# Marks for routing by GpSimd and ScalarE in place of VectorE comparisons

### Which function is being tuned?

```python
q = (xb @ w_q).reshape(tb, PEER_HEADS, 2, PEER_D_KEY // 2)
s = jnp.einsum("thmd,mkd->thmk", q, sub_keys).astype(jnp.float32)
s_top, i_top = lax.top_k(s, K)                      # K = 16, 8 heads, 2 halves of 128 keys
cand = (s_top[:, :, 0, :, None] + s_top[:, :, 1, None, :]).reshape(tb, PEER_HEADS, K * K)
cand_idx = (i_top[:, :, 0, :, None] * PEER_N_KEYS + i_top[:, :, 1, None, :]).reshape(tb, PEER_HEADS, K * K)
best, pos = lax.top_k(cand, K)
expert = jnp.take_along_axis(cand_idx, pos, axis=-1)
gate = jax.nn.softmax(best, axis=-1)
...
return h + peer(rmsnorm(h, norm2_gain), peer_w_q, peer_sub_keys, peer_u, peer_v)
```

### What does the change do?

GpSimd subtracts the place from the beginnings (and from the ranks) into `hit`. ScalarE makes marks of the differences in two passes each: relu(1 - relu(x)) for the beginnings, relu(1 - |x|) for the ranks. The numbers are whole, so the results are 1 or 0 as before. `topf` and the two arrays of places (`place`) have two buffers, so that GpSimd may lag a block behind VectorE; the expert numbers are formed at the end of VectorE's block. The last block keeps the comparisons on VectorE.

```diff
--- before.py
+++ after.py
@@ -1701,13 +1701,14 @@
         cut = sb("r_cut", [P, 16, KEYS])
         top = sb("r_top", [P, 16, TOPK])
         topi = sb("r_topi", [P, 16, TOPK], U32)
-        topf = sb("r_topf", [P, 16, TOPK])
+        topf = [sb(f"r_topf{b}", [P, 16, TOPK]) for b in range(2)]
         cand = sb("r_cand", [P, PHEADS, CANDS])
         ccut = sb("r_ccut", [P, PHEADS, CANDS])
         best = sb("r_best", [P, PHEADS, TOPK])
         pos = sb("r_pos", [P, PHEADS, TOPK], U32)
         posi = [sb(f"r_posi{j}", [P, SLOTS], U32) for j in range(2)]
-        posf = [sb(f"r_posf{j}", [P, SLOTS]) for j in range(4)]
+        place = [[sb(f"r_place{b}{j}", [P, SLOTS]) for j in range(2)] for b in range(2)]
+        posf = [sb(f"r_posf{j}", [P, SLOTS]) for j in range(2)]
         rank, begins = sb("r_rank", [P, TOPK]), sb("r_begins", [P, TOPK])
         hit = [sb(f"r_hit{j}", [P, SLOTS, TOPK]) for j in range(2)]
         pick = [sb(f"r_pick{j}", [P, SLOTS]) for j in range(2)]
@@ -1716,7 +1717,7 @@
         hn = [sb(f"r_hn{b}", [P, D]) for b in range(2)]
         sq = sb("r_sq", [P, D])
         g2 = sb("g2", [P, DC])
-        eps = sb("r_eps", [P, 1])
+        eps, one = sb("r_eps", [P, 1]), sb("r_one", [P, 1])
         ms, rt = sb("r_ms", [P, 2]), sb("r_rt", [P, 2])
         gsum = sb("r_gsum", [P, PHEADS])
         pace = sb("r_pace", [P, 32])
@@ -1735,6 +1736,8 @@
         w_in = [sem(f"r_w_in{j}") for j in range(PHEADS // 2)]
         rank_done, q_done, q_copied, sc_done, sc_read = (sem(f"r_{n}") for n in ("rank", "q_done", "q_copied", "sc_done", "sc_read"))
         dve_q, dve_f, pos_done, gate_done = (sem(f"r_{n}") for n in ("dve_q", "dve_f", "pos_done", "gate_done"))
+        pick_taken = sem("r_pick_taken")
+        apart, away = ([sem(f"r_{n}{j}") for j in range(2)] for n in ("apart", "away"))
         marked, folded, pick_done = ([sem(f"r_{n}{j}") for j in range(2)] for n in ("marked", "folded", "pick_done"))
         last_stored = c.software_semaphore("r_last_stored")
         shift_done, exp_done, turned, kept, stored = (sem(f"r_{n}") for n in ("shift_done", "exp_done", "turned", "kept", "stored"))
@@ -1780,14 +1783,20 @@
                 pool.iota(rank[:], pattern=[[1, TOPK]], base=0, channel_multiplier=0,
                           allow_small_or_imprecise_dtypes=True).then_inc(rank_done, 1)
                 pool.wait_ge(rank_done, 1)
+                pool.memset(one[:], 1.0)
                 pool.memset(eps[:], EPS).then_inc(eps_done, 1)
                 for n in range(TB - 1):
 
-                    pool.wait_ge(marked[1], n + 1)
+                    pool.wait_ge(pos_done, n + 1)
+                    for j, against in enumerate((begins, rank)):
+                        if n:
+                            pool.wait_ge(pick_done[j], n)
+                        nc.gpsimd.tensor_tensor(hit[j][:], against[:].unsqueeze(1).broadcast_to([P, SLOTS, TOPK]),
+                                                place[n % 2][j][:].unsqueeze(2).broadcast_to([P, SLOTS, TOPK]), ALU.subtract).then_inc(apart[j], 1)
                     for j, rows in ((0, slice(0, 8)), (1, slice(8, 16))):
                         pool.wait_ge(marked[j], n + 1)
                         h4 = hit[j].rearrange("p (h s) r -> p h s r", h=PHEADS)
-                        nc.gpsimd.tensor_tensor(h4, h4, topf[:, rows, :].unsqueeze(2).broadcast_to([P, PHEADS, TOPK, TOPK]),
+                        nc.gpsimd.tensor_tensor(h4, h4, topf[n % 2][:, rows, :].unsqueeze(2).broadcast_to([P, PHEADS, TOPK, TOPK]),
                                                 ALU.mult).then_inc(folded[j], 1)
                         for fold in range(4):
                             width = TOPK >> (fold + 1)
@@ -1798,6 +1807,7 @@
                             else:
                                 if n:
                                     pool.wait_ge(turned, n)
+                                    pool.wait_ge(pick_taken, min(n, GB))
                                 nc.gpsimd.tensor_tensor(pick[j][:].unsqueeze(2), hit[j][:, :, 0:1], hit[j][:, :, 1:2],
                                                         ALU.add).then_inc(pick_done[j], 1)
 
@@ -1843,6 +1853,15 @@
                 def gates_of(n):
                     act.wait_ge(shift_done, n + 1)
                     nc.scalar.activation(gates[n % 2][:], gates[n % 2][:], ACT.Exp).then_inc(exp_done, 1)
+
+                def marks(n, j):
+
+                    if n == TB - 1:
+                        return
+                    act.wait_ge(apart[j], n + 1)
+                    nc.scalar.activation(hit[j][:], hit[j][:], (ACT.Relu, ACT.Abs)[j]).then_inc(away[j], 1)
+                    act.wait_ge(away[j], n + 1)
+                    nc.scalar.activation(hit[j][:], hit[j][:], ACT.Relu, bias=one[:, 0:1], scale=-1.0).then_inc(marked[j], 1)
 
                 def keep_turned(n):
                     act.wait_ge(turned, n + 1)
@@ -1866,10 +1885,12 @@
                     gates_of(n)
                     if n + 2 < TB:
                         keep_queries(n + 2, 0)
+                    marks(n, 0)
                     if n:
                         keep_turned(n - 1)
                     if n + 2 < TB:
                         keep_queries(n + 2, 1)
+                    marks(n, 1)
                 keep_turned(TB - 1)
 
             @block.tensor
@@ -2049,15 +2070,13 @@
                                                 top[:, 0:8, a0:a0 + an].unsqueeze(3).broadcast_to([P, PHEADS, an, bn]),
                                                 top[:, 8:16, 0:bn].unsqueeze(2).broadcast_to([P, PHEADS, an, bn]), ALU.add)
                     dve.wait_ge(dve_q, n * PER + links[0])
-                    if n:
+                    if n >= 2:
                         for j in range(2):
-                            dve.wait_ge(pick_done[j], n)
-                    if 1 <= n <= GB:
-                        nc.vector.scalar_tensor_tensor(out=expert_tok[:, n - 1, :], in0=pick[1][:], scalar=float(KEYS), in1=pick[0][:],
-                                                       op0=ALU.mult, op1=ALU.add)
-                    nc.vector.tensor_copy(topf[:, 8:16, :], topi[:, 8:16, :])
-                    nc.vector.tensor_copy(topf[:, 0:8, 0:1], topi[:, 0:8, 0:1])
-                    step(nc.vector.scalar_tensor_tensor(out=topf[:, 0:8, 1:TOPK], in0=topi[:, 0:8, 1:TOPK], scalar=1.0,
+                            dve.wait_ge(pick_done[j], n - 1)
+                    top_of, at = topf[n % 2], place[n % 2]
+                    nc.vector.tensor_copy(top_of[:, 8:16, :], topi[:, 8:16, :])
+                    nc.vector.tensor_copy(top_of[:, 0:8, 0:1], topi[:, 0:8, 0:1])
+                    step(nc.vector.scalar_tensor_tensor(out=top_of[:, 0:8, 1:TOPK], in0=topi[:, 0:8, 1:TOPK], scalar=1.0,
                                                         in1=topi[:, 0:8, 0:TOPK - 1], op0=ALU.mult, op1=ALU.subtract))
                     settle()
                     top16(PHEADS, best, pos, cand, ccut, lambda: None, lambda: None)
@@ -2066,7 +2085,7 @@
                     posr = pos.rearrange("p h s -> p (h s)")
                     for j, by in enumerate((7, 3)):
                         nc.vector.tensor_scalar(posi[j][:], posr, by, None, ALU.bitwise_and)
-                    step(nc.vector.tensor_copy(posf[0][:], posr))
+                    step(nc.vector.tensor_copy(at[0][:], posr))
 
 
                     if n >= 2:
@@ -2074,19 +2093,19 @@
                     nc.vector.tensor_tensor(gate[:], best[:], best[:, :, 0:1].broadcast_to([P, PHEADS, TOPK]),
                                             ALU.subtract).then_inc(shift_done, 1)
                     settle()
-                    nc.vector.tensor_tensor(hit[0][:], begins[:].unsqueeze(1).broadcast_to([P, SLOTS, TOPK]),
-                                            posf[0][:].unsqueeze(2).broadcast_to([P, SLOTS, TOPK]), ALU.is_le).then_inc(marked[0], 1)
-                    for j, (below, of) in enumerate(((16, posf[0]), (40, posi[0]), (56, posi[1]))):
-                        ins = nc.vector.scalar_tensor_tensor(out=posf[1 + j][:], in0=posf[0][:], scalar=float(below), in1=of[:],
+                    for to, below, of in ((at[1], 16, at[0]), (posf[0], 40, posi[0]), (posf[1], 56, posi[1])):
+                        ins = nc.vector.scalar_tensor_tensor(out=to[:], in0=at[0][:], scalar=float(below), in1=of[:],
                                                              op0=ALU.is_lt, op1=ALU.mult)
                     step(ins)
                     settle()
-                    step(nc.vector.tensor_tensor(posf[1][:], posf[1][:], posf[2][:], ALU.max))
+                    step(nc.vector.tensor_tensor(at[1][:], at[1][:], posf[0][:], ALU.max))
                     settle()
-                    nc.vector.tensor_tensor(posf[1][:], posf[1][:], posf[3][:], ALU.max).then_inc(pos_done, 1)
-                    dve.wait_ge(pos_done, n + 1)
```

(15 more changed lines are left out.)

### What did one profiled run look like?

One profiled execution on the slowest core, in us unless ns is written; L12 is line 12 of the kernel. 1 busy time (PEld: TensorE's weight loads), 2 busy tenths in 40 slices (PEclk: granted clock), 3 DMA queues, 4 the chain that ended last, 5 costly groups with the idle time before them and its releaser, 6 DMA issues. The chain is left out here.

```text
span 4986.7 us, 67125 instructions
## 1 busy us (share of the span) xinstructions
PE 4502.3 (90%) x22876; PEld 3655.6 (73%) x22876; DVE 3526.6 (71%) x7392; ACT 1507.5 (30%) x2679; POOL 2076.8 (42%) x1767
## 2 busy tenths in 40 slices
PE   7999999478699979988479599999999999999999
PEld 6888888334244458666368498999988899899888
DVE  3000000497488722289999599999999999999999
ACT  3111110266377622122179222222222222222221
POOL 4122210121154401035469455555555555555554
PEclk9999999788799989999789799999999999999999
DMA  4222221200411143211047999999999899999998
GB/s 132 85 85 85 85 73 41 63 32 22 173 56 55 36 180 113 91 35 43 13 138 225 346 338 332 330 341 339 330 337 335 317 337 337 332 338 337 328 337 296
DMA packets 377834, 978.57 MB, mean 196 GB/s; under 512 B 31145, under 2 KB 157385, under 8 KB 377545
## 3 DMA queue, kind: packets, MB, share of 16 engines
q0 software_dynamic: 156416, 575.12, 31.6%
q1 hardware_dynamic: 204320, 391.02, 23.0%
q10 hardware_dynamic: 16976, 11.01, 0.7%
HBM read 858.96 MB, written 116.75 MB: 196 GB/s over the span
## 5 line engine op out<-in xcount | busy, mean ns | idle before, releaser
L2508 PE MATMUL e_ph<-e_x,e_u 128*128 128x384 f32 x6144 | 1212.6, 339 | 28.1 <-DVE e_x L2573 15.9
L2508 PEld LDWEIGHTS e_ph<-e_x,e_u 128*128 128x128 f32 x6144 | 1100.7, 189 | 98.9 <-POOL e_u L2481 16.6
L2530 PE MATMUL e_po<-e_v,e_w 128*128 128x512 f32 x3840 | 990.7, 393 | 48.7 <-DVE e_v L2606 39.2
L2530 PEld LDWEIGHTS e_po<-e_v,e_w 128*128 128x128 f32 x3840 | 712.2, 188 | 166.7 <-DVE e_v L2606 39.6
L2488 POOL DMA_INDIRECT e_row<-in_v_exp,expert_tok x512 | 607.4, 1186 | 481.6 <-DVE e_tok L2633 430.4
L2488 POOL DMA_INDIRECT e_row<-in_u_rows,expert_tok x512 | 589.8, 1152 | 504.8 <-DVE e_row L2622 455.5
L324 PE MATMUL proj_acc<-xn,w_tile 128*128 128x512 f32 (+1 forms) x3456 | 678.8, 358 | 5.2 <-POOL w_tile L354 5.2
L2633 DVE SCALAR_TENSOR_TENSOR e_tok<-e_row,e_slot,e_tok 128x1024 f32<-128x1024 f32 x512 | 656.0, 1287 | 9.7 <-DMA e_tok<-h_tok_dram 9.7
L324 PEld LDWEIGHTS proj_acc<-xn,w_tile 128*128 128x128 f32 x3456 | 575.9, 188 | 108.0 <-POOL w_tile L354 5.4
L2622 DVE SCALAR_TENSOR_TENSOR e_row<-e_row,e_tok 128x1024 f32<-128x1024 f32 x512 | 620.5, 1217 | 0.9 <-DMA e_row<-in_u_rows,expert_tok 0.8
L2453 ACT ACTIVATE e_w<-e_act 128x384 fp32r<-128x384 f32 x256 | 134.7, 526 | 1240.0 <-DVE e_act L2587 1240.0
(11 more groups left out here) (333 smaller groups left out, 6421.3 us busy)
## 6 DMA issues: line engine op xcount, KB each, us to landing
e_u_raw<-in_u_exp SPq DMA_DIRECT2D x128, 512.0 KB, 6.6
e_v_raw<-in_v_exp SPq DMA_DIRECT2D x128, 512.0 KB
e_g<-gates_dram SPq DMA_DIRECT2D x128, 384.0 KB, 6.6
gates_dram<-g_out SPq DMA_DIRECT2D x5, 8192.0 KB, 30.4
feat_dram<-proj_out POOLq DMA_DIRECT2D x50, 640.0 KB, 5.3
w_raw<-in_w_feat SPq DMA_DIRECT2D x50, 512.0 KB, 5.2
raw<-feat_dram SPq DMA_DIRECT2D x22, 640.0 KB, 5.9
mx_gate<-feat_dram SPq DMA_DIRECT2D x16, 640.0 KB, 4.0
```

The costliest lines, as they stand in the source:

```text
L2508: ins = nc.tensor.matmul(ph[q % 2][:, 0:tn], u[b][j][:, kk, :], xs[m][:, kk, t0:t0 + tn], start=(i == 0), stop=(i == 3 * DC - 1))
L2530: ins = nc.tensor.matmul(out, w[b][j][:, blk * P:(blk + 1) * P], v[2 * odd + b][m][:, half * HALF:(half + 1) * HALF], start=(n == 0 and (f ...
```

### How fast was the old version?

| what | us |
| --- | --- |
| median of three runs (4993.69 to 5004.09) | 4999.19 |
| span of the profiled execution, first to last instruction | 4986.7 |
| TensorE busy in the span | 4502.3 |
| VectorE busy in the span | 3526.6 |
| GpSimd busy in the span | 2076.8 |
| ScalarE busy in the span | 1507.5 |

### What was predicted before the run?

In routing, the loop through TensorE, ScalarE and VectorE's short reciprocal sets the period. Terms: +12 for five periods, +1 first, +3 ahead of the last root, -9 behind it (+7), +4 clock: +11 us, 5010 us, range 4997 to 5022.

### What happened to the run time?

The kernel now needs 0.51% more time.

The changed kernel takes 5020.93 us (median of 8 runs, 5010.82 to 5029.57) against 4996.64 us of the kernel before (8 runs): ratio 1.0051, 95% interval 1.0038 to 1.0064, about 25 us slower. The profiled spans, 5024.8 and 4986.7 us, differ by more, but 12.97 us of that lies ahead of the copy of block 2's second queries (2184.15 against 2171.18), almost all in stages that the change does not touch.

The account below looks back on a forecast made before the run.

Parts of the forecast that it names:

- Passes in the loop: In routing, two ScalarE rank-mark passes enter the query loop, 2.0 us each, 4.0 a period, making the period about 40.4 us.
- GpSimd's two subtractions off the path: In routing, GpSimd gains two subtractions of about 4.5 us a block; its work, some 28 us, still fits the period.
- The clock: TensorE in routing idles about 5 us a period, and its lower granted clock after waiting was estimated to cost +4 us.
- VectorE's saving of 9 us behind the last root: In the blocks behind the last root, VectorE keeps its saving from comparisons removed: 2 x 4.58 = -9 us.
- +3 for the passes ahead of the last root: ScalarE's passes ahead of the last root cost about +3 us, after what VectorE was late there.
- The rival: Passes find slack, loop floor stays 36.35 us; six periods save 12 us, tail 9: 4978 us; faster 0.10, same 0.38.
- the first term: ScalarE's rank-mark passes lengthen the routing loop: five periods cost +12 us and the first about +1.

### Why the prediction had the side right and the size wrong

The main cause of the loss was forecast: ScalarE's two passes for the rank marks stand in the loop in which ScalarE copies the queries, forms the next block's root and scales its rows, and TensorE turns these rows, adds up and makes the next queries. The passes lengthen that loop. With two such passes alone put into the kernel before, it took 1.0050 of its time, 23.4 us more in routing; with the rank passes moved behind the next block's features, the changed kernel went from 1.0051 to 1.0002. The forecast was +11 us; +26.4 us were measured in routing, 23.1 of them in six periods of the loop (253.34 - 230.26).

- **Passes in the loop: right.** The prediction put them at 4.0 us a period; they push the root back by 3.85. The loop's floor before, 36.35 us in its two shortest periods, and 3.85 make 40.2; with 16 products added to fill TensorE's wait, the two periods in which the clock stayed at 1.00 took 40.18 us. Six such periods are 241.2 us, +10.9 on 230.26; the forecast had +13.
- **GpSimd's two subtractions off the path: right in the loop, wrong behind it.** The prediction asked only whether they fit GpSimd's time. They do: they took 3.66 us each, not 4.5, and GpSimd was busy for 25.7 of some 42 us of a period. It did not ask what VectorE does meanwhile.
- **The clock: right in kind, too small.** TensorE waits 5.4 us in most periods, as forecast (5), and the granted clock is 0.50 behind that wait. The prediction put this at +4 us in all; it is 42.22 - 40.2 = 2.0 us in each of six periods, 12 us.
- **VectorE's saving of 9 us behind the last root: wrong, and the larger miss.** The prediction had -9 for two blocks without the comparisons and +3 for the passes ahead of the last root, -6 together; measured is +3.3 (113.18 - 109.88, from the last copy of second queries that a root follows to the last store). The +3 came: from that copy to the next exponential it took 24.09 us, 20.73 before. The two blocks hardly shrank (35.26 and 35.93 us against 35.77 and 35.73). In the second the 4.58 us of comparisons that left came back as a product of the gates of 3.62 us in place of 1.07, sums of candidates of 2.07 in place of 0.56, and a cast of 0.63 in place of 0.22, each of which ended just behind a GpSimd operation. With GpSimd's subtractions cut to one place, the product took 0.29 us and these blocks 32.7 to 33.1 us.
- **The rival, that the passes find slack in the loop and the kernel takes 4978 us: did not come.** Even with the passes taken out of the loop the kernel only equals the one before (1.0002): a period fell to 37.60 us, not to 36.35, and the stretch behind the last root still took 113.46 us, since VectorE's relief is mostly eaten by waits for GpSimd: of the 41 us of comparisons that left it, some 26 came back in its product of the gates, its sums and two casts.

The miss adds up: 8 us more for the clock and 9 more behind the last root, less 2 of the first term, lead from 11 to 26. Two steps failed. The prediction took it that a VectorE operation keeps its duration when GpSimd is given more work; in place of a saving of 9 us the two blocks gave 0.3. And it put the slower clock behind TensorE's wait at 4 us, where it cost 12.

Each of these long VectorE operations ended just behind a GpSimd operation (the product of 3.62 us at 2505.59 us, GpSimd's subtraction at 2505.44). The trace agrees with a rule of the Trainium skill (SBUF — State Buffer, section SBUF: two separate sides): VectorE and GpSimd share a pair of ports as an exclusive lock, and the loser blocks for the whole instruction. It names VectorE operations with two SBUF inputs and those in two-port modes; here products and sums with two inputs wait (3.62 us), and casts with one input (4.50 us), of which no run shows whether they are in such a mode. The rule alone would have put the forecast saving in doubt, but not said how much of it goes: that hangs on which operations meet.

What stays open: what the change would bring with the passes out of the loop and VectorE's casts, products and sums kept clear of GpSimd's operations. Such an order was not tried.

### What carries over to other kernels?

Before work is moved to an engine with idle time, follow that engine's program in order: a pass put ahead of a short operation that a loop needs (here the root) was paid in full each period, 3.85 us of it, though the engine was busy for only 16.8 of 42 us. And work moved from VectorE to GpSimd is not free for VectorE: look at which VectorE operations will begin while the new GpSimd operations run. Here products, sums and casts waited for the end of the one that they met; VectorE's searches (MAX8, FIND_INDEX8, MATCH_REPLACE8) did not and kept their 0.20 to 0.30 us. Where a change makes TensorE wait longer in every period, price the slower stretch behind the wait as well as the wait.

### What was not expected of the hardware?

With GpSimd's subtractions cut to one place, a VectorE group of four small sums (0.87 us alone) took 7.19 us, longer than the GpSimd product of 4.63 us that it met. GpSimd's folding followed at once: one sum ended just behind the product, and another, 2.42 us long, just behind the first fold of 2.53 us. Moving GpSimd's work in time moved the wait to another VectorE operation rather than removing it, and the periods then alternated between two lengths, 36.3 and 42.1 us.
